# Weight stream of a decoder layer: four chunks per transfer instead of two

## What was changed

A transfer brings four chunks (2 MB, 16 KB in a row per partition), and the ring's 12 slots form three groups of four with a semaphore each. A group is loaded again when all four of its chunks have been used, and a chunk can be worked on when all four of its group have landed. The number of slots, the order of the chunks and the work on a chunk stay.

```diff
-    return chunks.reshape(NCH // 2, 2, P, CW).transpose(0, 2, 1, 3)
+    return chunks.reshape(NCH // 4, 4, P, CW).transpose(0, 2, 1, 3)
...
-    raw2 = [place(f"raw2_{i}", [P, 2, CW]) for i in range(RAW // 2)]
-    raw = [raw2[i // 2][:, i % 2, :] for i in range(RAW)]
+    raw4 = [place(f"raw4_{i}", [P, 4, CW]) for i in range(RAW // 4)]
+    raw = [raw4[i // 4][:, i % 4, :] for i in range(RAW)]
...
-    raw_in = [sem(f"raw_in{i}") for i in range(RAW // 2)]
+    raw_in = [sem(f"raw_in{i}") for i in range(RAW // 4)]
...
-                pe.wait_ge(raw_in[n % RAW // 2], 16 * (n // RAW + 1))
+                pe.wait_ge(raw_in[n % RAW // 4], 16 * (n // RAW + 1))
...
-        for m in range(NCH // 2):
-            slot = m % (RAW // 2)
-            if 2 * m >= RAW:
-                sp.wait_ge(w_used, 2 * m - RAW + 2)
-            sp.dma_start(raw2[slot], a["weights"][m]).then_inc(raw_in[slot], 16)
+        for m in range(NCH // 4):
+            slot = m % (RAW // 4)
+            if 4 * m >= RAW:
+                sp.wait_ge(w_used, 4 * m - RAW + 4)
+            sp.dma_start(raw4[slot], a["weights"][m]).then_inc(raw_in[slot], 16)
...
-                act.wait_ge(raw_in[n % RAW // 2], 16 * (n // RAW + 1))
+                act.wait_ge(raw_in[n % RAW // 4], 16 * (n // RAW + 1))
```

## The computation

```python
mod = (silu(c) @ w_ada + b_ada).reshape(nb, 6, 1, 2048)
h = rms_norm(x, norm_g[0]) * (1 + mod[:, 1]) + mod[:, 0]
q, k, v, p, gb, gc, hc, gl = jnp.split(h @ w_in, SPLITS, axis=-1)
...
merged = gates[:, :, 0] * br_a + gates[:, :, 1] * br_b + gates[:, :, 2] * br_c
x = x + mod[:, 2] * rms_norm(merged @ w_o, norm_g[1])
h2 = rms_norm(x, norm_g[2]) * (1 + mod[:, 4]) + mod[:, 3]
uc = causal_dwconv(h2 @ w_up, ffn_conv_w)
f = (gelu(uc[..., :D_FF]) * uc[..., D_FF:]) @ w_down
x = x + mod[:, 5] * rms_norm(f, norm_g[3])
```

## Where the time went without the edit

| what | before |
|---|---|
| time, median of 2 runs | 1147.16 us (1146.74 to 1147.58) |
| the profiled execution's own time | 1147.06 us |
| its span, slowest core (all: 1133.0 to 1145.3) | 1145.3 us |
| TensorE matmul busy | 1025.5 us (90%) |
| VectorE busy | 738.1 us (64%) |
| ScalarE busy | 623.0 us (54%) |
| moved by DMA | 366.69 MB, mean 320 GB/s |
| SyncE's DMA queue: packets, MB, share of 16 engines | 48848, 352.88, 91.6% |
| chain that ended last | PE 46%, DMA 29%, DVE 16%, ACT 5% |

### Profiler output for the unedited kernel

One profiled execution on the slowest core, in us unless ns is written; L12 is line 12 of the kernel. 1 busy time (PEld: TensorE's weight loads), 2 busy tenths in 40 slices (PEclk: granted clock), 3 DMA queues, 4 the chain that ended last, 5 costly groups with the idle time before them and its releaser, 6 DMA issues.

```text
span 1145.3 us, 12562 instructions; the slowest of 8 cores (1133.0 to 1145.3 us)
## 1 busy us (share of the span) xinstructions
PE 1025.5 (90%) x4654; PEld 630.4 (55%) x4654; DVE 738.1 (64%) x849; ACT 623.0 (54%) x785; POOL 153.4 (13%) x203
## 2 busy tenths in 40 slices
PE   3968988989899999999998896799899999999997
PEld 0324544444456576766765561456566666666564
DVE  0232342211236688778669783689899999898777
ACT  0521211211246576777665562587787777776764
POOL 3000030000004026100012202012221112120000
PEclk9978888999999899999899997899999999999999
DMA  9989999899999999899799999999999999999995
GB/s 278 322 254 319 341 333 344 285 337 322 338 338 310 319 323 342 274 297 303 279 318 328 323 344 342 330 343 333 334 341 326 342 339 332 335 338 339 342 341 180
DMA packets 55071, 366.69 MB, mean 320 GB/s; under 512 B 9547, under 2 KB 9563, under 8 KB 11064
## 3 DMA queue, kind: packets, MB, share of 16 engines
q1 hardware_dynamic: 48848, 352.88, 91.6%
q0 software_dynamic: 6160, 13.00, 4.0%
q10 hardware_dynamic: 2, 0.01, 0.0%
HBM read 364.62 MB, written 1.24 MB: 319 GB/s over the span
## 4 chain that ended last, share of the span: by engine, by line
PE 46%; DMA 29%; DVE 16%; ACT 5%; issue 2%; POOL 1%; DVEq 0%; ACTq 0%
DMA raw<-in_weights 26%; DVE wlo L1479 12%; PE Y L399 10%; PE Y L400 9%; PE Y L401 9%; DMA mod_sum<-in_b_ada 4%; ACT whi L1160 3%; DVE t L1421 3%; PE M L582 2%; PE S L582 2%; ACT t L1092 1%; PE B L399 1%; PE B L441 1%; PE S L503 1%; PE B L401 1%
## 5 line engine op out<-in xcount | busy, mean ns | idle before, releaser
L1479 DVE TENSOR_TENSOR wlo<-raw,whi 128x1024 fp32r<-128x1024 f32 x480 | 584.4, 1259 | 228.1 <-ACT whi L1160 216.8
L1160 ACT CAST whi<-raw 128x1024 fp32r<-128x1024 f32 x480 | 488.2, 1049 | 306.6 <-DMA raw<-in_weights 253.0
L399 PE MATMUL Y<-whi,hMh 128*97 128x512 f32 x672 | 276.6, 412 | 30.7 <-DVE wlo L1479 30.5
L400 PE MATMUL Y<-whi,hMl 128*97 128x512 f32 x672 | 269.3, 401 | 0.0
L401 PE MATMUL Y<-wlo,hMh 128*97 128x512 f32 x672 | 269.1, 400 | 0.0
L399 PEld LDWEIGHTS Y<-whi,hMh 128*97 128x97 f32 x672 | 111.6, 166 | 97.4 <-DVE wlo L1479 53.7
L401 PEld LDWEIGHTS Y<-wlo,hMh 128*97 128x97 f32 x672 | 111.8, 166 | 48.1
L400 PEld LDWEIGHTS Y<-whi,hMl 128*97 128x97 f32 x672 | 112.0, 167 | 42.3 <-issue 0.5
L582 PE MATMUL S<-raw,cZ 128*32 128x512 f32 x384 | 68.8, 669 | 22.8 <-DMA raw<-in_weights 22.7
L582 PE MATMUL M<-raw,cZ 128*32 128x512 f32 x384 | 64.9, 666 | 23.8 <-DMA raw<-in_weights 23.8
L694 POOL DMA_DIRECT2D mod_sum<-in_b_ada x24 | 11.9, 498 | 262.1 <-PE B L441 150.1
(11 more groups left out here) (344 smaller groups left out, 1195.9 us busy)
## 6 DMA issues: line engine op xcount, KB each, us to landing
raw<-in_weights SPq DMA_DIRECT2D x336, 1024.0 KB, 11.5
xW<-in_xW POOLq DMA_DIRECT2D x4, 1024.0 KB, 29.6
gate<-in_norm_g POOLq DMA_DIRECT2D x2, 776.0 KB, 14.3
bias<-d_bias POOLq DMA_DIRECT2D x4, 384.0 KB, 19.0
xM<-in_xM POOLq DMA_DIRECT2D x1, 776.0 KB, 15.7
scale<-in_norm_g POOLq DMA_DIRECT2D x1, 776.0 KB, 13.1
x<-in_xN POOLq DMA_DIRECT2D x1, 776.0 KB, 7.8
out_y<-mg SPq DMA_DIRECT2D x4, 128.0 KB, 2.3
```

The source lines that it names most:

```text
L399: pe.matmul(dst, xh, hi, start=first, stop=False, skip_group_check=True)
L400: pe.matmul(dst, xl, hi, start=False, stop=False, skip_group_check=True)
L1160: act.copy(whi[m % HI], raw[n % RAW]).then_inc(w_hi, 1)
L1479: dve.tensor_tensor(wlo[n % RAW], raw[n % RAW], whi[m % HI], ALU.subtract).then_inc(w_lo, 1)
```

## Timing with the edit

Change in run time: +7.8%.

The change made the kernel 7.8% slower: 1238.89 us median against 1147.9 us, with a ratio of 1.0778 (95% interval 1.0729 to 1.0828).

The account below looks back on a forecast made before the run. From 700 us on the weight stream through the DMA engines was taken to set the pace. 1147 us, plus 27.5 (25 for transfers, 2.5 for the end), less 8 for longer rows, gave about 1167 us, range 1140 to 1208 us.

Parts of the forecast that it names:

- The direction and the main mechanism: Weight ring: groups of four held longer, DMA engines run dry where VectorE or TensorE is late; slower, about 1167 us.
- The sum for the reserve: Weight ring: 18.7 us of slots less 10.3 us hold leaves 8.4; less 6.2 us own transfer, 2.2 us remain.
- the price of the spent reserve: Weight stream: DMA engines running dry were to cost 0.15 us on each of 168 transfers, 25 us.
- about 5 us: Weight queue: the reserve of about 5 us would be gone with groups of four, just fitting on average.
- The hold: Ring slots, landing to next issue: about 7.2 us for a pair, about 10.3 us for a group of four.
- the danger: From 700 us on: DMA never idle, VectorE and TensorE busy up to 94%, so little could be caught up.
- The gain of 8 us from longer rows: Weight transfers: 8 us were taken off the forecast time for longer rows.
- The end: After the last landing: four chunks instead of two are worked on, adding 2.5 us.
- The rival of a gain, a higher rate through longer rows: Stream from 700 us: 16 KB rows raise the rate 3%, saving 22 us, about 1125 us; over 2% faster: chance 0.06.

## Review

### Why the prediction was wrong

The main cause of the 7.8%: a ring of three groups of four leaves too little loaded ahead, and the DMA engines run dry. The stream's queue had no packet under way for 193 us instead of 96 us, while the time in which it had one stayed the same (1042 and 1049 us). With transfers of 1 MB and rows of 8 KB as before, but reloaded by four and used by four, the kernel took 1.069 times as long; with the old pairs and eight slots instead of twelve, 1.125 times.

Point by point:

- **The direction and the main mechanism were right.** The forecast was that a group is held for longer, that its own transfer takes a larger part of the ring, and that the queue would run dry where the consumers are late. It did, as the stretches of 131 to 238 GB/s around 200 to 204 and 1014 to 1018 us show.
- **The sum for the reserve sorts the cases, but does not give the size of the loss.** The forecast took what the slots hold (18.7 us of stream), less the time held (7.2 us for a pair, 10.3 us for a group), less the own transfer (3.1 or 6.2 us). The table gives that remainder, worked out for each kernel, beside what was measured; "empty" is the span less the queue's share of it, both from the profiled execution. At the same remainder of 2.2 us the losses run from 6.9% to 12.5%.

| kernel | remainder, us | queue empty, us | time to before |
|---|---|---|---|
| before: 12 slots, pairs | 8.4 | 96 | 1 |
| reload by four only | 5.3 | 121 | 1.019 |
| start of work by four only | 5.3 | 112 | 1.018 |
| 10 slots, pairs | 5.3 | 135 | 1.027 |
| reload and start by four, 8 KB rows | 2.2 | 189 | 1.069 |
| the change: 2 MB, 16 KB rows | 2.2 | 193 | 1.078 |
| 8 slots, pairs | 2.2 | 250 | 1.125 |

- **The step that failed is the price of the spent reserve: 0.15 us on each of 168 transfers, 25 us.** It was a guess, and nothing in the rows carried it. The time without a weight packet grew by 97 us, or 0.58 us on a transfer, and the span by 89.2 us. The reserve that was lost is larger than the "about 5 us" forecast: by the forecast's own numbers it was 8.4 less 2.3, or 6.1 us. A remainder of 2.2 us against the 2.3 us of a small transfer by itself, which covers its start and landing, was already no reserve at all; the forecast said so, and then priced it as if only the exceptions cost. The runs show a knee: from 8.4 to 5.3 us of remainder 2 to 3% are lost, from 5.3 to 2.2 us 5 to 10% more.
- **The hold came from a median, and the stage was the wrong one.** The 7.2 us were the ring's 18.7 us less the median of 11.5 us between issue and landing, over all stages, and the danger was looked for from 700 us on, where VectorE and TensorE are busy up to 94%. Of the 89.2 us, 68.5 us had been lost before the first eviction of an `up` unit, and only 20.7 us came after it. Before the change the DMA share was already 0.98 in the stage of values and keys and 1.00 in the next, so the stream had hardly any slack there either. With the change, in the stage of values and keys, one value chunk keeps the ring for 10.1 us from the start of its split to the end of its multiplications, and the chunks behind it are then used in a burst (20 multiplications in 2.7 us). The next load went out 11.2 us after that group's landing, where the forecast had 10.3 us. The engines' busy share says nothing of that; the longest time that one chunk keeps its slot does. The forecast took a turn of the ring at the full rate, 18.7 us; the mean turn was 20.5 us before and 22.0 us after (1145.3 and 1234.5 us over 56 turns). Less the medians of 11.5 and 10.6 us from issue to landing, that is a hold of about 9.0 and 11.4 us, in place of 7.2 and 10.3 us.
- **The gain of 8 us from longer rows did not come.** The queue was under way for 1042 us with 16 KB rows, 7 us less than before, but for 0.846 x 1228.5 = 1039 us with 8 KB rows handled by four; so the 7 us are not the rows'. The Trainium skill, on the page "DMA: Bandwidth & Descriptors", section "Rules for kernel authors", asks for transfers of at least 1 MiB for full bandwidth; the trace agrees in so far as going from 1 MB to 2 MB gained nothing that shows.
- **The end.** Expected were 2.5 us more after the last landing. From the first split that the last landing released to the end of the span it is 15.2 us (1219.26 to 1234.5) in place of 13.4 us (1131.88 to 1145.3): 1.8 us more, so this term was about right.
- **The rival of a gain, a higher rate through longer rows, had no part.** In the `up` stage the rate at work is the same: 319 GB/s at a share of 0.95 is 336, against 337 at 1.00.

A smaller part was not tested by itself: TensorE's granted clock fell from 0.89 to 0.75 in the first stage, from 0.93 to 0.88 in that of values and keys and from 0.95 to 0.90 in the next. It fell behind a wait: TensorE was busy for 1.16 of the 6 us from 184 us on, and from 190 to 194 us its granted clock was 0.50, the level of 1.2 GHz. In the value chunk at 193 us a multiplication takes 0.43 us; two microseconds later, back at 2.4 GHz (1.00), it takes 0.23 us. TensorE's busy time rose by 17.9 us with the same instructions, a fifth of the 89.2 us. How much of that lengthened the holds of the slots, and so the holes, stays open.

### What to carry to other kernels

Before making the transfers of a ring larger, take its slots as microseconds of stream and subtract, for the slowest kind of chunk and not for the median, the time from landing to the last use of the whole group, the group's own transfer, and the start of a transfer. Where little remains (2.2 us here), the stream stops again and again, for 193 of 1234.5 us. That the slowest chunk is a better measure than the median was read from one stage of the trace and not tested. Coarser reload and coarser start of work cost 1.9% and 1.8% alone, where two of the twelve slots taken away cost 2.7%, and together 6.9%, more than their sum. Larger transfers repay this only if the rate at a full DMA share rises, and here it didn't.

### What had not been expected of the hardware

Around a hole the stream ran for a short time well above its usual rate: 434 GB/s in the 2 us from 1018 us, behind a hole, and 410 GB/s in those from 198 and 1012 us, ahead of one, where a whole stage at a full share shows 337. The slowest core was core 2. In the 4 us from 196 us, core 3 moved only 139 GB/s; in the 2 us from 1016 us it moved 418 while core 2 moved 172, and in the next 2 us it moved 256 while core 2 moved 434.

The traces of all eight cores of the change show this as a rule. They were cut into stretches of 4 us from 80 to 1080 us, each core's counted from its own start. A core whose DMA share was 0.95 or more moved 376 GB/s on the average when the core with the neighbouring number (0 and 1, 2 and 3, 4 and 5, 6 and 7) had a share under 0.70 (114 stretches), and 329 GB/s when that core had 0.95 or more as well (746 stretches). With the neighbour at 0.95 or more, a dry core of another pair made little difference: 336 against 327 GB/s. With eight slots in pairs the two averages were 385 and 323 GB/s. So a part of what one core leaves unused in a hole goes to its neighbour at once.

The Trainium skill, in "HBM Reference", section "Specifications (TRN2)", says that two cores share the bandwidth of their part of the memory, with about 358 GB/s for each when both stream and about 425 for one alone. The trace agrees with the sharing; the rates here were 329 GB/s with both streaming and 376 GB/s beside a core that was mostly dry, over stretches of 4 us. Single stretches of 2 us are few packets, and their bytes may be put down to the wrong stretch.
